# Up projection of a streaming encoder layer: fp32r high and low parts in place of full fp32 products

**Profile.** The page is one execution under the profiler, slowest core; times in us unless marked ns, Lnnn a source line. Parts: engine busy times, 40 slices in busy tenths (PEclk is TensorE's granted clock), DMA queues, the critical chain, the costliest instruction groups (busy, mean ns, idle before and its releaser), DMA issues.

```text
span 721.8 us, 10277 instructions; the slowest of 8 cores (669.4 to 721.8 us)
## 1 busy us (share of the span) xinstructions
PE 691.6 (96%) x4216; PEld 620.6 (86%) x4216; DVE 274.5 (38%) x704; ACT 190.1 (26%) x525; POOL 55.7 (8%) x101
## 2 busy tenths in 40 slices
PE   3599999999999999999999988999999999999997
PEld 2488878788777888899999988998689999999997
DVE  4468656454356525532133056552102222220000
ACT  4386232333141324311201254443100111110000
POOL 1011010100001111100000101121000000000000
PEclk9778878788899999999999999999998888888889
DMA  7952323233202221222033599999829997766000
GB/s 218 269 165 88 150 76 145 65 140 141 99 15 89 71 110 45 77 87 79 0 111 126 119 322 276 279 293 329 320 99 316 347 355 276 252 234 233 1 17 15
DMA packets 32014, 116.34 MB, mean 161 GB/s; under 512 B 5704, under 2 KB 14312, under 8 KB 23008
## 3 DMA queue, kind: packets, MB, share of 16 engines
q1 hardware_dynamic: 23152, 86.04, 35.1%
q0 software_dynamic: 8816, 29.65, 13.4%
HBM read 108.20 MB, written 7.48 MB: 160 GB/s over the span
## 4 chain that ended last, share of the span: by engine, by line
PE 90%; DMA 5%; DVE 2%; SPq 1%; issue 1%; ACT 1%; DVEq 0%; POOLq 0%; ACTq 0%
PE banks L900 22%; PE banks L710 15%; PE banks L711 14%; PE banks L712 14%; PE banks L1042 9%; DMA x_others_T<-x_T 3%; DMA fkT_head<-fox_keys_T 2%; PE banks L737 2%; PE banks L738 2%; PE banks L937 2%; PE banks L831 1%; PE banks L999 1%; PE banks L981 1%; PE banks L925 1%; SPq L584 1%
## 5 line engine op out<-in xcount | busy, mean ns | idle before, releaser
L710 PE MATMUL banks<-w_hi,x_others_lo 128*128 128x512 f32 (+1 forms) x336 | 126.2, 375 | 20.0 <-DVE w_lo L524 12.4
L711 PE MATMUL banks<-w_lo,x_others_hi 128*128 128x512 f32 (+1 forms) x336 | 124.2, 370 | 0.0
L712 PE MATMUL banks<-w_hi,x_others_hi 128*128 128x512 f32 (+1 forms) x336 | 123.8, 368 | 0.0
L710 PEld LDWEIGHTS banks<-w_hi,x_others_lo 128*128 128x128 f32 x336 | 66.0, 196 | 29.1 <-issue 21.8
L712 PEld LDWEIGHTS banks<-w_hi,x_others_hi 128*128 128x128 f32 x336 | 66.1, 197 | 7.9
L711 PEld LDWEIGHTS banks<-w_lo,x_others_hi 128*128 128x128 f32 x336 | 66.2, 197 | 7.2
L524 DVE TENSOR_TENSOR w_lo<-w_raw,w_hi 128x2048 fp32r<-128x2048 f32 (+2 forms) x20 | 36.6, 1865 | 24.1 <-ACT w_hi L518 24.1
L1176 ACT ACTIVATE row_squares<-banks 128x128 f32<-128x128 f32 x64 | 16.8, 277 | 69.8 <-PE banks L712 69.8
L900 PE MATMUL banks<-h_gained,w_extra 128*128 128x132 f32 x256 | 35.2, 309 | 0.0
L900 PEld LDWEIGHTS banks<-h_gained,w_extra 128*128 128x128 f32 x256 | 34.9, 223 | 0.0
L518 ACT CAST w_hi<-w_raw 128x2048 fp32r<-128x2048 f32 (+2 forms) x20 | 30.5, 1562 | 2.6 <-DMA w_raw<-w_strips 2.5
(11 more groups left out here) (318 smaller groups left out, 1167.7 us busy)
## 6 DMA issues: line engine op xcount, KB each, us to landing
w_raw<-w_own SPq DMA_DIRECT2D x21, 1024.0 KB, 9.7
w_plain<-w_own SPq DMA_DIRECT2D x21, 1024.0 KB, 9.9
w_extra<-w_own SPq DMA_DIRECT2D x18, 1024.0 KB, 10.6
w_raw<-w_strips SPq DMA_DIRECT2D x10, 1024.0 KB, 6.6
fkT_head<-fox_keys_T POOLq DMA_DIRECT2D x8, 536.0 KB, 8.3
neg_cumsum_bc<-neg_cumsum POOLq DMA_DIRECT2D x8, 536.0 KB, 11.0
w_raw<-w_fv SPq DMA_DIRECT2D x6, 688.0 KB, 5.6
x_rows<-x_tok POOLq DMA_DIRECT2D x8, 512.0 KB, 7.1
```

Of the source, the lines that this page charges most:

```text
L710: nc.tensor.matmul(out, a_lo, b_hi, start=first, stop=False)
L711: nc.tensor.matmul(out, a_hi, b_lo, start=False, stop=False)
L712: return nc.tensor.matmul(out, a_hi, b_hi, start=False, stop=last)
```

**Starting point.**

| what | value |
|---|---|
| time, median of 3 runs | 682.93 us |
| profiled execution, span of the slowest core (core 0) | 721.8 us |
| spans of all cores in it | 669.4 to 721.8 us |
| mean granted TensorE clock, cores 0 to 3 / 4 to 7 (medians) | 0.909 / 0.991 |
| core 4: span, mean granted clock | 669.4 us, 0.992 |
| slowest core: TensorE matmul / VectorE / ScalarE busy | 96% / 38% / 26% |
| share of the chain that ended last: TensorE / DMA | 90% / 5% |

**Computes.**

```python
def merge_and_mlp(h, ret_o, fox_o, ga, gb, w_ret_out, w_fox_out, w_o, norm2_g, w_ff1, w_ff2):
    m = jax.nn.sigmoid(ga) * (ret_o @ w_ret_out) + jax.nn.sigmoid(gb) * (fox_o @ w_fox_out)
    h = h + m @ w_o
    u = jax.nn.relu(rmsnorm(h, norm2_g) @ w_ff1)     # w_ff1: 1024 x 4096, fp32
    return h + (u * u) @ w_ff2                       # w_ff2: 4096 x 1024, fp32
```

**Modification.** The weights of an up unit are split in place: ScalarE copies them as fp32r into a high part, VectorE writes the rest as the low part over the raw weights. The normalised input is held as 132 high columns followed by 132 low ones. Each step is one product of the low weights with the 132 high columns and one of the high weights with all 264; the tile's second half is copied out by ScalarE and added by VectorE. The scaling moves to GpSimd. An up unit now holds two of the former buffers, so there are four up buffers, and the loads of six down units are issued between up loads.

```diff
+UP_SPLIT = (2, 3, 0, 1)
+DOWN_SLOTS = (12, 13, 8, 9, 10, 11, 0, 1, 2, 3, 4, 5, 6, 7)
...
-    return (u - U_RET) % PLAIN_SLOTS
+    if u < U_UP:
+        return u - U_RET
+    if u < U_DOWN:
+        return 2 * ((u - U_UP) % SPLIT_SLOTS)
+    return DOWN_SLOTS[(u - U_DOWN) % PLAIN_SLOTS]
...
-            for u in range(2, UNITS):
+            for u in range(2, U_UP + SPLIT_SLOTS):
+                load(u)
+            for x in range(EXTRA_SLOTS):
+                load(U_DOWN + x)
+                load(U_UP + SPLIT_SLOTS + x)
+            for u in range(U_UP + SPLIT_SLOTS + EXTRA_SLOTS, U_DOWN):
+                load(u)
+            for u in range(U_DOWN + EXTRA_SLOTS, UNITS):
                 load(u)
...  GpSimd
+            for f in range(FC):
+                wait_dense_read(pool, N_UP + f)
+                if f >= 2:
+                    pool.wait_ge(u_ok, f - 1)
+                nc.gpsimd.tensor_tensor(rl_scaled[:, f % 2, :], rl[:, f % 2, :], rt2[:, 1, :], ALU.mult).then_inc(scaled_ok, 1)
...  TensorE
+            def up_unit(x):
+                pe.wait_ge(up_lo_ok, x + 1)
+                wh, wl = (t[x % SPLIT_SLOTS][:].rearrange("p (k m) -> p k m", k=KC) for t in (w_up_hi, w_up_lo))
+                for c in range(2):
+                    n = N_UP + 2 * x + c
+                    dense_free(n)
+                    out = dense(n)[:, 0:MINE]
+                    for k in range(KC):
+                        if x == 0 and c == 0:
+                            pe.wait_ge(hn_ok, k + 1)
+                        nc.tensor.matmul(out, wl[:, k, c * P:c * P + P], hn[:, k, 0:MINE], start=k == 0, stop=False, skip_group_check=True)
+                        mm = nc.tensor.matmul(dense(n)[:, 0:2 * MINE], wh[:, k, c * P:c * P + P], hn[:, k, :], start=False, stop=k == KC - 1,
+                                              skip_group_check=True)
+                    mm.then_inc(dense_done, 1)
...  ScalarE
+            def up_high(x):
+
+                u = U_UP + x
+                act.wait_ge(plain_in[slot_of(u)], 16 * turns_in_slot(u))
+                if x < SPLIT_SLOTS:
+                    wait_dense(act, N_RET + 2 * (slot_of(u) + 2) - 1)
+                else:
+                    wait_dense(act, N_UP + 2 * (x - SPLIT_SLOTS + 1) - 1)
+                s = x % SPLIT_SLOTS
+                nc.scalar.copy(w_up_hi[s][:], w_raw[UP_SPLIT[s]][:]).then_inc(up_hi_ok, 1)
...
             for f in range(FC):
+                if f % 2 == 0 and f // 2 + 3 < FC // 2:
+                    up_high(f // 2 + 3)
                 n = N_UP + f
                 wait_dense(act, n)
                 if f >= 2:
-                    act.wait_ge(u_ok, f - 1)
-                nc.scalar.activation(rl[:, f % 2, :], dense(n)[:, 0:MINE], ACT.Relu).then_inc(dense_read[n % 2], 1)
+                    wait_dense_read(act, n - 2)
+                nc.scalar.copy(side[:, f % 2, :], dense(n)[:, MINE:2 * MINE]).then_inc(side_ok, 1)
...  VectorE
+            def up_low(x):
+
+                dve.wait_ge(up_hi_ok, x + 1)
+                s = x % SPLIT_SLOTS
+                nc.vector.tensor_tensor(w_up_lo[s][:], w_raw[UP_SPLIT[s]][:], w_up_hi[s][:], ALU.subtract).then_inc(up_lo_ok, 1)
...
             for f in range(FC):
-                wait_dense_read(dve, N_UP + f)
-                link(nc.vector.tensor_tensor(rl_scaled[:, f % 2, :], rl[:, f % 2, :], rt2[:, 1, :], ALU.mult))
-                nc.vector.tensor_tensor(uT[:, f, :], rl_scaled[:, f % 2, :], rl[:, f % 2, :], ALU.mult).then_inc(u_ok, 1)
+                if f % 2 == 0 and f // 2 + 3 < FC // 2:
+                    up_low(f // 2 + 3)
+                dve.wait_ge(side_ok, f + 1)
+                if f >= 2:
+                    dve.wait_ge(u_ok, f - 1)
+                nc.vector.tensor_tensor(rl[:, f % 2, :], dense(N_UP + f)[:, 0:MINE], side[:, f % 2, :], ALU.add).then_inc(dense_read[(N_UP + f) % 2], 1)
+                if f:
+                    squares(f - 1)
+            squares(FC - 1)
```

More of the change, by code:

```diff
@@ L116, in slot_of, with slots_held @@
         return (u - U_FQ) % (2 * SPLIT_SLOTS)
-    return (u - U_RET) % PLAIN_SLOTS
+    if u < U_UP:
[3 more added lines that the diff above has]
+    return DOWN_SLOTS[(u - U_DOWN) % PLAIN_SLOTS]
+def slots_held(u):
+    return (slot_of(u), slot_of(u) + 1) if U_UP <= u < U_DOWN else (slot_of(u),)
 def split_slot_under(slot):
@@ L127, in user_before @@
     for v in range(u - 1, (U_FQ if u >= U_FQ else 0) - 1, -1):
-        if slot_of(v) == slot_of(u):
+        if slot_of(u) in slots_held(v):
             return v
@@ L338, in layer @@
     hsq = place(80.25, "h_squares", [P, KC, MINE])
-    hn = place(88.5, "h_gained", [P, KC, MINE])
+    side = place(104, "up_side_products", [P, 2, MINE])
+    w_up_hi = [w_hi[i] for i in UP_SPLIT]
+    w_up_lo = [w_lo[i] for i in UP_SPLIT]
+    hn = place(84.375, "h_gained_hi_then_lo", [P, KC, 2 * MINE], F32R)
     rt2 = place(92.625, "h_mean_square_and_inverse", [P, 2, MINE])
@@ L434, in layer @@
     hn_ok = sem("h_gained_ready")
+    hn_hi_ok = sem("h_gained_hi_ready")
+    up_hi_ok = sem("up_weights_hi_ready")
+    up_lo_ok = sem("up_weights_lo_ready")
+    side_ok = sem("up_side_products_read")
+    rt2_ok = sem("h_mean_square_ready")
+    scaled_ok = sem("relu_scaled_ready")
     down_done = sem("down_done")
@@ L704, in _ @@
             pool.dma_start(vc[:], cv).then_inc(vc_in, 16)
+            pool.wait_ge(rt2_ok, 1)
+            for f in range(FC):
[3 more added lines that the diff above has]
+                nc.gpsimd.tensor_tensor(rl_scaled[:, f % 2, :], rl[:, f % 2, :], rt2[:, 1, :], ALU.mult).then_inc(scaled_ok, 1)
         @block.tensor
@@ L1016, in _ @@
                 turned_unit(U_WO + x, N_WO + 2 * x, mT, m_ok if x == 0 else None)
-            turned_unit(U_UP, N_UP, hn, hn_ok)
+            def up_unit(x):
[12 more added lines that the diff above has]
+                    mm.then_inc(dense_done, 1)
+            up_unit(0)
             for k in range(KC):
@@ L1023, in _ @@
             for x in range(1, FC // 2):
-                turned_unit(U_UP + x, N_UP + 2 * x, hn)
+                up_unit(x)
             for half in range(2):
@@ L1307, in _ @@
             nc.scalar.copy(foT[:, :, 0:OWN_S], turn(G_SO)[:, 0:KC * OWN_S].rearrange("p (k t) -> p k t", k=KC)).then_inc(turn_read[G_SO % 2], 1)
+            def up_high(x):
[7 more added lines that the diff above has]
+                nc.scalar.copy(w_up_hi[s][:], w_raw[UP_SPLIT[s]][:]).then_inc(up_hi_ok, 1)
+            for x in range(3):
+                up_high(x)
             for q in range(KC):
                 wait_dense_read(act, N_WO + q)
+                nc.scalar.activation(hn[:, q, 0:MINE], hT[:, q, :], ACT.Copy, scale=g2T[:, q:q + 1]).then_inc(hn_hi_ok, 1)
                 nc.scalar.activation(hsq[:, q, :], hT[:, q, :], ACT.Square).then_inc(hsq_ok, 1)
             for f in range(FC):
+                if f % 2 == 0 and f // 2 + 3 < FC // 2:
+                    up_high(f // 2 + 3)
                 n = N_UP + f
@@ L1756, in _ @@
                 nc.vector.tensor_tensor(mT[:, q, :], mT[:, q, :], mt[:, q % 2, :], ALU.add).then_inc(m_ok, 1)
+            def up_low(x):
+                dve.wait_ge(up_hi_ok, x + 1)
+                s = x % SPLIT_SLOTS
+                nc.vector.tensor_tensor(w_up_lo[s][:], w_raw[UP_SPLIT[s]][:], w_up_hi[s][:], ALU.subtract).then_inc(up_lo_ok, 1)
+            for x in range(3):
+                up_low(x)
             for q in range(KC):
@@ L1760, in _, with squares @@
                 nc.vector.scalar_tensor_tensor(hT[:, q, :], dense(n)[:, 0:MINE], 0.5, hT[:, q, :], ALU.mult, ALU.add).then_inc(dense_read[n % 2], 1)
-                wait_dense_read(dve, n)
-                nc.vector.tensor_scalar(hn[:, q, :], hT[:, q, :], g2T[:, q:q + 1], None, ALU.mult).then_inc(hn_ok, 1)
+                dve.wait_ge(hn_hi_ok, q + 1)
+                nc.vector.scalar_tensor_tensor(hn[:, q, MINE:], hT[:, q, :], g2T[:, q:q + 1], hn[:, q, 0:MINE], ALU.mult, ALU.subtract
+                                               ).then_inc(hn_ok, 1)
             dve.wait_ge(hs_done, 1)
             link(nc.vector.tensor_scalar(rt2[:, 0, :], ps[:, SC, 0:MINE], 1.0 / D, EPS, ALU.mult, ALU.add))
-            link(nc.vector.reciprocal(rt2[:, 1, :], rt2[:, 0, :]))
+            nc.vector.reciprocal(rt2[:, 1, :], rt2[:, 0, :]).then_inc(rt2_ok, 1)
+            def squares(f):
+                dve.wait_ge(scaled_ok, f + 1)
+                nc.vector.scalar_tensor_tensor(uT[:, f, :], rl[:, f % 2, :], 0.0, rl_scaled[:, f % 2, :], ALU.max, ALU.mult).then_inc(u_ok, 1)
             for f in range(FC):
-                wait_dense_read(dve, N_UP + f)
-                link(nc.vector.tensor_tensor(rl_scaled[:, f % 2, :], rl[:, f % 2, :], rt2[:, 1, :], ALU.mult))
-                nc.vector.tensor_tensor(uT[:, f, :], rl_scaled[:, f % 2, :], rl[:, f % 2, :], ALU.mult).then_inc(u_ok, 1)
+                if f % 2 == 0 and f // 2 + 3 < FC // 2:
[7 more added lines that the diff above has]
```

(1 more changed line is left out.)

**Estimate beforehand.** TensorE bounds the up projection before the change; afterwards late weight loads and in-order splits hold up its drains. Six pairs of units at 7.0 us each add 42 us to 682.9 us, giving 725 us, range 706 to 748 us.

**Effect.** New time over old: 1.103, so slower.

The kernel became slower: 752.7 us (median; 751.34 to 754.37) against 682.9 us before, a ratio of 1.103 with a 95% interval of 1.100 to 1.106.

The account below looks back on a forecast made before the run.

Parts of the forecast that it names:

- The new products gain TensorE nothing: Up projection: TensorE itself should gain little, the new pair of products taking 227 to 240 ns against 225 ns.
- Twelve units wait for their loads, 42 us of idle time: Up projection: twelve units loaded late make six pairs, each adding 7.0 us while TensorE idles, 42 us on the chain.
- One chain: Up projection, end of unit x to start of x+2: landing 6.6, high split 1.6, low split 1.9, add 0.3: 10.4 us.
- Two units then take 14.2 us: the chain and a unit at full clock: Up projection: the 10.4 us chain with unit x+2 itself makes two units take about 14.2 us instead of 7.2 us.
- a lower clock: Up projection: a lower clock after TensorE idles would add more time; no size given.
- Everything ahead of the up projection stays as it is: Stages before the up projection: unstated in the prediction, whose sum gave them no added time.
- The down projection does not change: Down projection: it should itself not change; no time added.

**Why the prediction was wrong in size and right in direction.**

The main cause of the 69.8 us is the wait for weights inside the up projection: TensorE stood idle for 42.5 us of it on core 4, 38.7 us of that because ScalarE and VectorE split the weights of a unit three ahead before they drain a finished tile, and with four buffers the load of those weights had been issued only when the unit before had ended. With the splits moved to two units ahead and nothing else, idle time fell from 39.1 to 13.1 us and the stage from 119.9 to 81.8 us on core 0. With loads and splits of units 4 to 15 left out it took 68.1 us.

- *The new products gain TensorE nothing.* Right. The forecast for a pair (the low weights with 132 columns, the high ones with 264) was 227 to 240 ns against 225 ns for a full fp32 product, from a 256-column fp32r product at 120 ns and from single-column records that still start 107 ns apart. The pair starts every 234 ns at full clock, and with loads and splits of units 4 to 15 left out the products came out about 2.5 us slower over the stage. What sets this pace for 396 columns was inferred from those rows and not tested by itself.
- *Twelve units wait for their loads, 42 us of idle time.* Right in mechanism; that the sum came out so close is partly luck. One chain, from the end of a unit to the start of the unit after next, was put at 10.4 us; the six measured 9.3 to 11.7 us, 10.2 us in the mean. Two errors cancelled in it: the splits took 1.90 and 2.29 us, not 1.6 and 1.9, and the landings 5.6 us in the mean, not 6.6. The six gaps of this kind made 38.7 us, and the forecast's own chain, less the unit that runs in it, leaves 40. The rest of the 42.5 us is a gap of 3.8 us that was not in the sum: ahead of unit 1 VectorE takes the mean square, a reciprocal and a low split before the first drain.
- *Two units then take 14.2 us: the chain and a unit at full clock.* Here the sum failed. From end to end the six pairs took 15.0 to 17.9 us, 16.5 us in the mean, as the unit behind each gap did not run at full clock: it took 5.5 to 6.7 us instead of 3.7, in the two windows read at a granted clock of 0.50 and 0.61. The prediction named a lower clock as something that would add, and gave it no time. By an estimate it cost 18.6 us of busy time; with filling products in six of the gaps the stage fell from 122.7 to 110.0 us on core 4, so 12.7 us of it came back although work was added (7.5 to 12.0 us on three other cores). Ahead of such a slow unit stood 8.0 us of idle time, then came a unit of 5.9 us at 0.61, then one of 3.9 us at 1.00. The Trainium skill, "TensorE: Matmul & The Clock Gate", section "HAM oscillation — how this bites in real kernels", describes this pattern: waits for transfers put the clock back to half, and each following tile starts slow. The trace agrees: all seven units behind a wait started at 0.43 us a pair, and six of these waits were for a drain that stood behind a load.
- *Everything ahead of the up projection stays as it is.* This was an unspoken part of the sum, and it failed. Three low splits (6.7 us in a row) stand on VectorE ahead of the output projection's drains, and that stage grew from 14.4 to 21.1 us. With two of the splits moved behind later drains it took 14.9 us.
- *The down projection does not change.* Right: 57.5 us before, 57.9 us after.

Forecast 725 us with at most 748 us, measured 752.7 us: 42.5 us of idle time, an estimated 18.6 us of half clock, 6.7 us ahead of the stage and 2.3 us of products make 70.1 us; only the idle time and a little for the products were in the sum.

**What to carry to other kernels.**

When a prefetch ring shrinks, count how early each load is now issued and which in-order engine meets its wait first: a split that waits for data blocks every drain behind it, though the drain has its own data. Split no further ahead than what has surely landed: one unit less took idle time from 39.1 to 13.1 us here. Putting the drains ahead of the splits may do as much; that was not run. Price a new gap on TensorE at its idle time plus the half-clock time of the unit behind it, and look ahead of the stage as well, for work that the change puts in front of an earlier stage's drains.

**What the runs showed of the hardware.**

- Filling a wait with products whose result nobody reads shortened the stage: 132 full fp32 products added, 12.7 us less on core 4 and 7.5 us less on core 5, with the granted clock at 0.93 to 0.94 instead of 0.75.
- A product of 132 and one of 264 fp32r columns took 234 ns together, and the two records of a full fp32 product of 132 columns 225 ns, both at full clock: the new form gained TensorE nothing.
- The unit of products behind a wait of 3.8 to 8.0 us took 5.5 to 6.7 us, the next one 3.7 us.
